# Expert blocks of 128 slots instead of 256, in three runs worked in turn

## The chip, the cores and the metric

The kernel runs on the eight cores of one Trainium2 chip. Each core works on two of the sixteen sequences, with the same program and without talking to the others. The metric is the device time of the slowest core, in microseconds (us).

## The reference, cut to what matters

One layer of a network over 2048 tokens of 1024 numbers per sequence: a mixing half (windowed attention and a gated recurrence, not touched here), then a mixture of experts, then a final norm.

```python
def _hier_moe(h, w_grp, b_grp, w_exp, b_exp, w1, w3, w2):
    t = h.reshape(B * L, D)
    g_logits = (t @ w_grp + b_grp).astype(F32)
    g_prob = softmax(g_logits); g_sel = argmax(g_logits)
    g_w = take_along_axis(g_prob, g_sel)
    e_in = the 4 logits (t @ w_exp + b_exp) of group g_sel
    top_v, top_i = lax.top_k(e_in, 2)
    w_top = softmax(top_v) * g_w
    e_id = g_sel * 4 + top_i                       # 2 of 16 experts
    for e in range(16):
        y = (silu(t @ w1[e]) * (t @ w3[e])) @ w2[e]   # 1024 -> 512 -> 1024
        out = out + gate[:, e] * y
x = x + ga_f * _hier_moe(h, ...)
return _rms(x, norm_final)
```

A core has 2 x 2048 tokens, so 8192 pairs of a token and an expert. How many pairs an expert gets depends on the data.

## The kernel before, in words

Each engine has its own program, written out by hand in order; waits on semaphores (`when`) tie them together, and `claim` makes TensorE wait until a PSUM bank has been read out. No planner is involved. The stages follow each other: p0 to p4 for both sequences (mixing, and in p4 the router), then `dsp` (sorting pairs by expert), `moe` (the experts) and `fin` (adding both experts' results, final norm).

**dsp.** VectorE turns the router's choices into one-hot rows (`Mb`), TensorE counts them by expert (`ne`) and gives each pair its rank in its expert (`C`, L1555). An expert gets `nblk` blocks, at least one; `endb` and `startb` are running sums, and a pair's slot is 256 x its expert's first block plus its rank (L1599). Then sixteen rounds of one-hot products (L1620 to L1623 on VectorE, L1655 on POOL, L1562 on TensorE) turn the map from pairs to slots around: `tok_u` has the token of every slot, `row_u` the row of the result array `ypair` it goes to. An empty slot has an index out of range, and the gather or scatter skips it. `wid_u` (L1624 to L1629, behind the rounds) has the row of the expert's matrices for each block, out of range where block n-2 had the same expert: its buffer then still has the matrices, and nothing is loaded. Meanwhile POOL loads expert 0's matrices (L1647, L1648). The stage ends with rep_pe and rep_dve, which spread a gate vector over all partitions (L1341 to L1352).

**moe.** There are 47 blocks of 256 slots, in the order of the experts, each in two halves of 128. This is the number that the worst routing needs; what is left over at the end is worked like the others, with empty slots. For a block:
- POOL gathers the tokens of both halves (`hblk`, three buffers, L1663), W13 (w1 and w3, 2 MB, L1667) and W2 (1 MB, L1667), two buffers each, and scatters the results (`yst`, four buffers of a half, L1674). All these go through POOL's one queue.
- TensorE turns each half by eight transposes (`turn_h`, L1714); VectorE copies them into `hTb` (L1795).
- TensorE multiplies: `up` (L1722) is 16 matmuls of 128x128 on 128x512 for w1 and 16 for w3. ScalarE takes silu of the first (`sa`, L1776), VectorE multiplies by the second (`ub`, L1814). TensorE turns `ub` (L1748), VectorE copies it to `uTb` (L1804), and `down` (L1732) is 16 matmuls more, which ScalarE evicts to `yst` (L1784).

TensorE's order interleaves blocks n and n-1 (L1737 to L1766): half of `up` w1 of n, transposes of ub of n-1, the rest of `up` w1, half of `down` of n-1, half of `up` w3, `turn_h` of n+1, the rest of `down` of n-1, `turn_h`, the rest of `up` w3. POOL's order in round n (L1691 to L1702): the h gathers of n+2, W2 of n+1 behind `down` of n-1, W13 of n+2 behind `up` of n, the scatters of n-1.

**fin.** For each of 32 tiles SP loads both results and the residual (L1822, L1823), and ScalarE, VectorE and POOL combine them.

Of the kernel before, what the change touches and what calls it, by code (L numbers as in the profile page):

```python
# [22 lines left out]
NBLK = 47  # L23
NF = 5
C_SU, C_IOTA, C_RAMP, C_FIRST, C_P, C_V2 = 0, 128, 256, 272, 276, 277
NDC = 341
# [103 lines left out]
def program(known, NB=2):  # L130
# [3 lines left out]
    with ExitStack() as es:  # L134
# [52 lines left out]
        W13L = [sem("w13_loaded%d" % i, 16) for i in range(2)]  # L187
        W2L = [sem("w2_loaded%d" % i, 16) for i in range(2)]
        HB_ = [sem("h_gathered%d" % i, 16) for i in range(3)]
# [118 lines left out]
        W13 = [A.take("W13_%d" % i, [128, 8192], BF16) for i in range(2)]  # L308
        W2 = [A.take("W2_%d" % i, [128, 4096], BF16) for i in range(2)]
        hblk = [A.take("hblk%d" % i, [128, 2, D], BF16) for i in range(3)]  # L310
        hTb = [A.take("hTb%d" % i, [128, 2, 8, 128], BF16) for i in range(2)]
        sa = [A.take("sa%d" % i, [128, 512], F32) for i in range(2)]
        ub = [A.take("ub%d" % i, [128, 512], BF16) for i in range(2)]
        uTb = A.take("uTb", [128, 2, 4, 128], BF16)
# [20 lines left out]
        tokf = A.take("tokf", [128, 2 * NBLK], F32)  # L335
        v2f = A.take("v2f", [128, 2 * NBLK], F32)
        pad = A.take("pad", [128, 2 * NBLK], F32)
        row_u = A.take("row_u", [128, 2 * NBLK], U32)
        tok_u = A.take("tok_u", [128, 2 * NBLK], U32)
        ohl = [A.take("ohl%d" % i, [128, 4, 128], BF16) for i in range(2)]  # L340
        ohe = A.take("ohe", [128, 4, 2 * NBLK], BF16)
        ohh = [A.take("ohh%d" % i, [128, 4, 2, 2 * NBLK], BF16) for i in range(2)]
# [1203 lines left out]
        def dsp_pe(pe):  # L1546
# [23 lines left out]
        def dsp_dve(dve):  # L1570
# [11 lines left out]
            iota = dspc[:, C_IOTA:C_IOTA + NBLK].rearrange("p (i o) -> p i o", o=1).to_broadcast([128, NBLK, 16])  # L1582
# [7 lines left out]
            ne = bank(3)[:, 0:16].rearrange("p (e o) -> p e o", o=1).to_broadcast([128, 16, 15])  # L1590
            ramp = dspc[:, C_RAMP:C_RAMP + 15].rearrange("p (o m) -> p o m", o=1).to_broadcast([128, 16, 15])
            nxt(e.tensor_tensor(cmp[:, 0:16, 0:15], ne, ramp, ALU.is_gt), "cmp")
# [65 lines left out]
        def h_gather(pool, n, last):  # L1658
            if n >= 3:
                pool.wait_ge(*when(PE, "htr", n - 3, 1))  # L1660
# [45 lines left out]
        def moe_pe(pe):  # L1706
# [30 lines left out]
            for n in range(NBLK + 1):  # L1737
# [21 lines left out]
                if n + 1 < NBLK:  # L1759
                    turn_h(n + 1, 0)  # L1760
# [295 lines left out]
```

## Time and profile before

| | us |
|---|---|
| Median of three runs | 3103.7 (3103.32 to 3113.84) |
| Profiled execution, its own time | 3131.6 |
| its span on the slowest core (core 7) | 3130.0 |
| dsp and moe, from the first counting matmul to the last scatter's issue | 2176.4 to 2873.7 |
| fin, to the end | 2874.9 to 3130.0 |

The spans of the eight cores go from 3079.9 to 3130.0 us. The rows below are from core 7, the times in them from the start of its span. PE is TensorE's matmuls, PEld its loads of the 128x128 operand, DVE VectorE, ACT ScalarE, SP the engine that issues plain transfers. A timeline row has start, length, engine, line, operation, result and operands; `xN` merges N like instructions, and brackets hold the idle time of the engine before the row with what ended it.

### The profile page before, as it was taken

What the parts mean: (1) busy time and instruction counts of PE and PEld (TensorE: products, weight loads), DVE (VectorE), ACT (ScalarE), POOL (GpSimd) and SP (SyncE); (2) the same over time, 40 slices, a digit from 0 to 9 for tenths busy, and PEclk for the clock granted to TensorE, in tenths of its full rate; (3) what the DMA queues carried; (4) which work ended last, traced back from release to release, by engine and by line L of the source; (5) the groups of instructions that cost most, each with busy time, mean ns of one, the idle gap of its engine ahead of it and who ended that gap; (6) DMA issues with size and microseconds to landing.
All of it is one profiled execution on the core that took longest, in us unless ns stands there. A gap on an engine that the chain in (4) does not pass through costs nothing.

```text
span 3130.0 us, 36375 instructions; the slowest of 8 cores (3079.9 to 3130.0 us)
## 1 busy us (share of the span) xinstructions
PE 2204.3 (70%) x12185; PEld 1304.1 (42%) x12185; DVE 1380.9 (44%) x2549; ACT 1227.1 (39%) x2110; POOL 899.0 (29%) x708
## 2 busy tenths in 40 slices
PE   7968876786748765976887574875599989896000
PEld 7964322243434665432333343474344444452000
DVE  0023544447574434344536766434622222222767
ACT  0042544668661326244567864131022222222333
POOL 0001111033335210111204232521344444453443
PEclk9999988798969668988879795866599999998555
DMA  5452899900015006199960002401198789832777
GB/s 158 146 154 92 108 134 141 132 11 11 1 28 212 34 24 211 19 141 137 131 96 11 11 1 66 183 34 54 66 318 265 241 258 337 287 126 82 261 257 265
DMA packets 88166, 410.33 MB, mean 131 GB/s; under 512 B 20653, under 2 KB 21293, under 8 KB 70064
## 3 DMA queue, kind: packets, MB, share of 16 engines
q0 software_dynamic: 44864, 226.66, 33.1%
q1 hardware_dynamic: 43120, 181.35, 17.5%
q8 instruction: 101, 1.65, 0.2%
q14 instruction: 81, 0.66, 0.1%
HBM read 463.07 MB, written 141.56 MB: 193 GB/s over the span
## 4 chain that ended last, share of the span: by engine, by line
PE 53%; DMA 15%; ACT 12%; DVE 11%; issue 8%; POOL 1%; SPq 0%; DVEq 0%; ACTq 0%; POOLq 0%
PE ps L1722 8%; PE ps L677 7%; PE ps L405 5%; DMA W<-wbf,wid_u 5%; PE ps L1732 4%; DMA wqk<-w_qk 4%; DMA yab<-ypair 4%; PE ps L1381 4%; PE ps L1432 3%; PE ps L945 3%; PE ps L1438 3%; PE ps L955 3%; PE ps L718 2%; PE ps L651 2%; PE ps L699 2%
## 5 line engine op out<-in xcount | busy, mean ns | idle before, releaser
L1722 PE MATMUL ps<-W,hTb 128*128 128x512 bf16 x1504 | 364.5, 389 | 42.5 <-DMA W<-wbf,wid_u 34.1
L677 PE MATMUL ps<-hT,wqk 128*128 128x512 bf16 x1024 | 246.9, 397 | 83.5 <-DMA wqk<-w_qk 73.5
L816 DVE SCALAR_TENSOR_TENSOR P<-ps,bias 128x256 f32<-128x256 f32 (+4 forms) x384 | 199.7, 571 | 80.2 <-PE ps L699 64.7
L1722 PEld LDWEIGHTS ps<-W,hTb 128*128 128x128 bf16 x1504 | 144.4, 100 | 211.9 <-issue 68.5
L759 ACT ACTIVATE Pt<-P 128x768 bf16<-128x768 f32 (+2 forms) x192 | 164.1, 875 | 109.4 <-DVE P L816 107.6
L945 PE MATMUL ps<-hT,wq 128*128 128x512 bf16 x768 | 192.0, 409 | 16.1 <-ACT sig L1058 9.5
L1795 DVE COPY hTb<-ps 128x1024 bf16<-128x1024 bf16 x94 | 65.0, 692 | 301.3 <-PE ps L1714 301.3
L677 PEld LDWEIGHTS ps<-hT,wqk 128*128 128x128 bf16 x1024 | 100.1, 101 | 218.9 <-issue 118.9
L1732 PE MATMUL ps<-W,uTb 128*128 128x512 bf16 x752 | 180.2, 383 | 2.6 <-ACT yst L1784 1.4
L405 PE MATMUL ps<-scT,wst 128*128 128x3 f32 x768 | 164.0, 353 | 17.6 <-DMA wst<-w_mod 17.6
L1667 POOL DMA_INDIRECT W<-wbf,wid_u x92 | 91.6, 996 | 293.3 <-PE ps L1714 208.9
L405 PEld LDWEIGHTS ps<-scT,wst 128*128 128x128 f32 x768 | 163.9, 333 | 17.6 <-issue 17.6
L791 DVE TENSOR_TENSOR t<-ps,ropeC_s 128x512 f32<-128x512 f32 x64 | 44.3, 692 | 281.7 <-PE ps L677 238.9
L1784 ACT ACTIVATE yst<-ps 128x512 f32<-128x512 f32 x188 | 102.2, 595 | 166.4 <-PE ps L1732 166.4
L1776 ACT ACTIVATE sa<-ps 128x512 f32<-128x512 f32 x94 | 51.1, 595 | 293.3 <-PE ps L1722 293.3
L624 POOL TENSOR_TENSOR qrot<-t,t 128x512 bf16<-128x512 f32 x32 | 40.5, 1266 | 406.6 <-DVE t L792 406.6
L699 PE MATMUL ps<-qrot,krot 64*128 64x384 bf16 (+3 forms) x448 | 101.2, 326 | 61.1 <-DVE P L816 32.3
L1844 POOL TENSOR_TENSOR yab<-yab,garep 128x1024 f32<-128x1024 f32 x32 | 101.2, 3163 | 145.3 <-DVE yab L1867 145.3
L1307 POOL TENSOR_TENSOR lf<-lf,Mid 128x1024 f32<-128x1024 f32 x32 | 60.2, 1898 | 271.9 <-ACT At L1071 169.2
L1438 PE MATMUL ps<-wr,h 128*128 128x20 f32 x512 | 91.3, 330 | 65.8 <-ACT h L1416 52.7
L500 PE MATMUL ps<-Dm,xst 128*128 128x128 f32 x576 | 82.9, 307 | 68.5 <-DVE Dm L482 57.0
L1454 POOL TENSOR_TENSOR hst<-hs,shrep 128x1024 bf16<-128x1024 f32 x32 | 75.1, 2346 | 184.2 <-DVE hs L1473 149.4
(266 smaller groups left out, 4513.9 us busy)
## 6 DMA issues: line engine op xcount, KB each, us to landing
wbf<-w POOLq DMA_DIRECT2D x48, 1024.0 KB, 28.0
yab<-ypair SPq DMA_DIRECT2D x32, 1024.0 KB, 8.5
wst<-w_mod SPq DMA_DIRECT2D x12, 2048.0 KB, 9.8
bias<-biasg SPq DMA_DIRECT2D x16, 1408.0 KB, 21.9
xst<-x SPq DMA_DIRECT2D x32, 512.0 KB, 5.2
xres<-x SPq DMA_DIRECT2D x32, 512.0 KB, 13.7
x<-xres SPq DMA_DIRECT2D x32, 512.0 KB, 2.8
xt<-x SPq DMA_DIRECT2D x32, 512.0 KB, 9.4
```

Of the source, the lines that this page charges most:

```text
L405: i = pe.e.matmul(pb[:, cc * 8:cc * 8 + 3], wst[j % 2][:, k, cc * 128:(cc + 1) * 128], scT[:, k, :], start=k == 0, stop=k == 7)
L677: i = pe.e.matmul(bank(6 + x), wqk[w][:, k, x * 128:(x + 1) * 128], hT[:, k, tsl], start=k == 0, stop=k == 7)
L699: i = pe.e.matmul(PS[x][:, col - lo:col - lo + n], krot[j % 2][hs, c * 128:(c + 1) * 128], qrot[j % 2][hs, q0:q0 + n], start=True, stop=True)
L759: e.activation(Pt[u % 2][:, lo:hi], P1[p % 2][:, 0:hi - lo], AF.Exp).then_inc(*done(ACT, "ex", b, u, p))
L816: i = e.scalar_tensor_tensor(dst, src, 0.125, bi, ALU.mult, ALU.add)
L945: i = pe.e.matmul(ps[:, j * 512:(j + 1) * 512], w[:, k, c0:c0 + 128], hT[:, k, h * 1024 + j * 512:h * 1024 + (j + 1) * 512], start=k == 0, ...
L1381: o = pe.e.matmul(bank(r), mixT[:, kc, i * 128:(i + 1) * 128], wo[:, kc, nh * 512:(nh + 1) * 512], start=kc == 0, stop=kc == 7)
L1438: i = pe.e.matmul(bank(6 + t % 2)[:, 0:20], h32[t % 3][:, k, :], wr32[:, k, :], start=k == 0, stop=k == 7)
L1722: i = pe.e.matmul(bank(b0 + hf), hTb[n % 2][:, hf, k, :], w, start=k == 0, stop=k == 7)
L1732: i = pe.e.matmul(bank(4 + hf), uTb[:, hf, kc, :], w, start=kc == 0, stop=kc == 3)
L1784: act.e.activation(yst[hb % 4][:, nh * 512:(nh + 1) * 512], bank(4 + hf), AF.Copy).then_inc(*done(ACT, "ys", n - 1, nh, hf))
L1844: pool.e.tensor_tensor(yb, yb, garep2[i // NT][:], ALU.mult).then_inc(*done(POOL, "yga", i))
```

## The change

There are now 79 blocks of 128 slots, which is again what the worst routing needs. The blocks stay sorted by expert, but they are worked in the order 0, 27, 53, 1, 28, 54 and so on: three runs in turn. Step n uses weight buffer n mod 3, and a load is skipped where step n-3, the block before it in its run, had the same expert. `C_ORD` is a constant row with the block of each step; it takes the place of the count row in the one-hot rounds and in the comparison that gives `wid_u`. That computation stands ahead of the slots now, and POOL issues the first three W13 and two W2 ahead of the one-hot rounds. W13 of step n+2 is asked for once `up` of step n-1 is done. There are four buffers of `hblk`, two of `uTb`; the PSUM banks that held two halves now hold two steps (`up`) or the two column halves (`down`).

```diff
-NBLK = 47
+NBLK = 79
+NSTR = 3
...
+            nxt(e.tensor_scalar(nblk[:], bank(3)[:, 0:16], 1.0 / 128.0, None, ALU.mult), "cmp")
...
+            nxt(e.tensor_tensor(full, ne, ramp, ALU.is_gt))
...
+            nxt(e.tensor_tensor(cmp[:], over_i(endb), order, ALU.is_le))
+            nxt(e.reduce_sum(widf[:], cmp[:, :, 0:15], AX.X))
+            nxt(e.tensor_tensor(same[:, NSTR:NBLK], widf[:, NSTR:NBLK], widf[:, 0:NBLK - NSTR], ALU.is_equal))
...
+            nxt(e.tensor_copy(wid_u[:], widf[:]), "wid")
             dve.wait_ge(*when(PE, "dsp", "C"))
...
-            nxt(e.scalar_tensor_tensor(Xs[:], sb, 256.0, C, ALU.mult, ALU.add), "Xs")
+            nxt(e.scalar_tensor_tensor(Xs[:], sb, 128.0, C, ALU.mult, ALU.add), "Xs")
...
-                e.tensor_tensor(ohe[:], over_q(dspc[:, C_IOTA:C_IOTA + 2 * NBLK], 2 * NBLK), over_j(hi_f[:, q], 2 * NBLK), ALU.is_equal)...
+                e.tensor_tensor(ohe[:], over_q(dspc[:, C_ORD:C_ORD + NBLK], NBLK), over_j(hi_f[:, q], NBLK), ALU.is_equal)...
...
-            nxt(e.tensor_tensor(cmp[:], over_i(endb), iota, ALU.is_le))
-            nxt(e.reduce_sum(widf[:], cmp[:, :, 0:15], AX.X))
-            nxt(e.tensor_tensor(same[:, 2:NBLK], widf[:, 2:NBLK], widf[:, 0:NBLK - 2], ALU.is_equal))
...
         def dsp_pool(pool):
...
-            pool.e.dma_start(out=W13[0][:], in_=wbf13_d[0:128, :]).then_inc(*done(W13L[0], 0))
-            pool.e.dma_start(out=W2[0][:], in_=wbf2_d[0:128, :]).then_inc(*done(W2L[0], 0))
+            pool.wait_ge(*when(DVE, "dsp", "wid"))
+            for n in range(NSTR):
+                w_gather(pool, W13, wbf13_d, W13L, n, last)
+            for n in range(2):
+                w_gather(pool, W2, wbf2_d, W2L, n, last)
...
+        def moe_pool(pool, last):
...
+            for n in range(3):
                 h_gather(pool, n, last_tok)
...
+            for n in range(NBLK + 2):
+                if 3 <= n + 2 < NBLK:
+                    pool.wait_ge(*when(PE, "b", n - 1))
+                    w_gather(pool, W13, wbf13_d, W13L, n + 2, last)
+                if 2 <= n + 1 < NBLK:
+                    if n >= 2:
+                        pool.wait_ge(*when(PE, "y", n - 2, 1))
                     w_gather(pool, W2, wbf2_d, W2L, n + 1, last)
...
+                if n + 3 < NBLK:
+                    h_gather(pool, n + 3, last_tok)
+                if n >= 2:
+                    y_scatter(pool, n - 2, last_pair)
...
+            def up(n, base_, b_, ks):
 
                 for k in ks:
...
+                    i = pe.e.matmul(bank(b_ + n % 2), hTb[n % 2][:, k, :], W13[n % NSTR][:, base_ + k * 512:base_ + (k + 1) * 512], start=k == 0, stop=k == 7)
...
             def down(n, nh):
-                claim(pe, [4], (ACT, ("ys", n, nh, 0)))
-                claim(pe, [5], (ACT, ("ys", n, nh, 1)))
+                claim(pe, [4 + nh], (ACT, ("ys", n, nh)))
                 for kc in range(4):
...
+                    i = pe.e.matmul(bank(4 + nh), uTb[n % 2][:, kc, :], W2[n % NSTR][:, o:o + 512], start=kc == 0, stop=kc == 3)
...
+            turn_h(0)
             for n in range(NBLK + 1):
                 if n < NBLK:
+                    pe.wait_ge(*when(W13L[n % NSTR], n))
+                    pe.wait_ge(*when(DVE, "hTb", n))
+                    claim(pe, [n % 2], (ACT, ("sa", n)))
+                    up(n, 0, 0, range(8)).then_inc(*done(PE, "a", n))
                 if n >= 1:
+                    pe.wait_ge(*when(DVE, "u", n - 1))
                     claim(pe, [6], (DVE, ("uTb", n - 1)))
+                    for kc in range(4):
+                        i = pe.e.transpose(tr(6)[:, kc * 128:(kc + 1) * 128], ub[(n - 1) % 2][:, kc * 128:(kc + 1) * 128], ident16[:])
                     i.then_inc(*done(PE, "utr", n - 1))
                 if n < NBLK:
+                    claim(pe, [2 + n % 2], (DVE, ("u", n)))
+                    up(n, 4096, 2, range(0, 4))
                 if n >= 1:
                     pe.wait_ge(*when(DVE, "uTb", n - 1))
+                    pe.wait_ge(*when(W2L[(n - 1) % NSTR], n - 1))
                     down(n - 1, 0)
                 if n + 1 < NBLK:
+                    turn_h(n + 1)
                 if n >= 1:
                     down(n - 1, 1)
                 if n < NBLK:
                     up(n, 4096, 2, range(4, 8)).then_inc(*done(PE, "b", n))
```

ScalarE's and VectorE's programs for `moe` follow with one half where they had two; each buffer of `sa`, `ub`, `hTb` and `uTb` alternates with the step.

## Rows read from the trace of the kernel before

**Rows 1.** The page's chain that ended last, shares of the span by line.
```profile
PE ps L1722 8%; PE ps L677 7%; PE ps L405 5%; DMA W<-wbf,wid_u 5%; PE ps L1732 4%; DMA wqk<-w_qk 4%; DMA yab<-ypair 4%; PE ps L1381 4%; PE ps L1432 3%; PE ps L945 3%; PE ps L1438 3%; PE ps L955 3%; PE ps L718 2%; PE ps L651 2%; PE ps L699 2%
```

**Rows 2.** Windows: us, busy PE, PEld, DVE, ACT, POOL; granted clock, DMA share, GB/s.
```profile
2265.00:2861.00 596.00, 552.56 (x3287) 276.60 (x3284) 152.93 (x228) 149.95 (x276) 270.83 (x269) 0.98 0.73 242
...
2600.00:2650.00 50.00, 44.39 (x261) 22.00 (x259) 12.75 (x19) 11.66 (x22) 23.99 (x24) 0.97 0.99 344
2800.00:2850.00 50.00, 50.00 (x308) 25.34 (x307) 14.85 (x23) 13.10 (x25) 24.62 (x25) 1.00 0.03 1
```

**Rows 3.** Line L1804: lengths in ns (least, median, most), first and last start.
```profile
L1804 DVE COPY uTb<-ps x47: 691/692/692, 2264.7 to 2861.2; 128x1024 bf16<-128x1024 bf16 x47
```

**Rows 4.** Timeline of a block in the stretch without transfers.
```profile
2814.40 0.61 PE L1748 MATMUL ps<-ident,ub 128*128 128x128 bf16 x8
...
2814.84 1.89 PE L1722 MATMUL ps<-W,hTb 128*128 128x512 bf16 x8
2815.11 0.69 DVE L1804 COPY uTb<-ps 128x1024 bf16<-128x1024 bf16 x1 [0.86 <-PE ps L1748]
...
2816.57 1.89 PE L1732 MATMUL ps<-W,uTb 128*128 128x512 bf16 x8
...
2826.85 0.69 DVE L1804 COPY uTb<-ps 128x1024 bf16<-128x1024 bf16 x1 [0.86 <-PE ps L1748]
```

**Rows 5.** Timeline of a block whose W came late.
```profile
2479.64 0.69 DVE L1804 COPY uTb<-ps 128x1024 bf16<-128x1024 bf16 x1 [2.02 <-PE ps L1748]
...
2489.24 1.29 DVE L1814 TENSOR_TENSOR ub<-sa,ps 128x512 bf16<-128x512 f32 x2 [1.10 <-PE ps L1722]
...
2492.49 3.57 PE L1722 MATMUL ps<-W,hTb 128*128 128x512 bf16 x8 [3.43 <-DMA W<-wbf,wid_u]
...
2497.02 0.69 DVE L1804 COPY uTb<-ps 128x1024 bf16<-128x1024 bf16 x1 [6.50 <-PE ps L1748]
```

**Rows 6.** Timeline of POOL in the same block.
```profile
2489.82 0.99 POOL L1667 DMA_INDIRECT W<-wbf,wid_u  x1 [1.18 <-PE ps L1722]
2491.08 1.01 POOL L1674 DMA_INDIRECT ypair<-yst,row_u  x1 [0.27 <-issue]
```

**Rows 7.** Line L1722's waits (us, times), and the group of L1814.
```profile
  DMA W<-wbf,wid_u: 34.1, 15
...
L1814 DVE TENSOR_TENSOR ub<-sa,ps 128x512 bf16<-128x512 f32 x94 | 60.4, 684 | 58.8 <-PE ps L1722 58.8
```

**Rows 8.** Timeline of the start of the expert stage.
```profile
2232.67 0.26 DVE L1639 TENSOR_TENSOR tok_u<-tokf,pad 128x94 uint32<-128x94 f32 x1
...
2247.17 1.06 PE L1714 MATMUL ps<-ident,hblk 128*128 128x128 bf16 x8
...
2248.33 0.69 DVE L1795 COPY hTb<-ps 128x1024 bf16<-128x1024 bf16 x1 [0.16 <-PE ps L1714]
...
2249.17 1.01 PE L1714 MATMUL ps<-ident,hblk 128*128 128x128 bf16 x8 [0.94 <-DVE hTb L1795]
...
2251.12 7.57 PE L1722 MATMUL ps<-W,hTb 128*128 128x512 bf16 x24 [0.94 <-DVE hTb L1795]
```

**Rows 9.** Timeline of the last scatter.
```profile
2872.71 0.97 POOL L1674 DMA_INDIRECT ypair<-yst,row_u  x1 [0.27 <-issue]
```

**Rows 10.** Groups by line in the sorting stage: busy us, mean ns; idle before, releaser.
```profile
L1623 DVE TENSOR_SCALAR ohh<-ohe,dspc_s 128x376 bf16<-128x376 bf16 x16 | 13.9, 870 | 0.0
...
L1620 DVE TENSOR_TENSOR ohe<-dspc_s,hi_f 128x376 bf16<-128x376 f32 x16 | 8.7, 546 | 1.9 <-DVE ohh L1623 0.4
...
L1610 DVE MEMSET hblk<- 128x2048 bf16 x3 | 5.3, 1765 | 1.3 <-issue 0.8 <-DVE hi_f L1608 0.6
...
L1624 DVE TENSOR_TENSOR cmp<-endb,dspc_s 128x752 f32<-128x752 f32 x1 | 0.9, 929 | 0.0
...
L1599 DVE SCALAR_TENSOR_TENSOR Xs<-startb,ps 128x512 f32<-128x512 f32 x1 | 0.7, 689 | 3.6 <-PE ps L1555 3.6
```

**Rows 11.** Line L1667: from issue to landing, least, median and most.
```profile
DMA to landing us min/median/max: 2.1/10.1/17.5
```

More of the change, by code:

```diff
@@ L307, in program @@
         A = Arena(nc, "moe", base)
[L308 to L311, printed above, removed]
+        W13 = [A.take("W13_%d" % i, [128, 8192], BF16) for i in range(NSTR)]
+        W2 = [A.take("W2_%d" % i, [128, 4096], BF16) for i in range(NSTR)]
+        hblk = [A.take("hblk%d" % i, [128, D], BF16) for i in range(4)]
+        hTb = [A.take("hTb%d" % i, [128, 8, 128], BF16) for i in range(2)]
         sa = [A.take("sa%d" % i, [128, 512], F32) for i in range(2)]
         ub = [A.take("ub%d" % i, [128, 512], BF16) for i in range(2)]
-        uTb = A.take("uTb", [128, 2, 4, 128], BF16)
+        uTb = [A.take("uTb%d" % i, [128, 4, 128], BF16) for i in range(2)]
         yst = [A.take("yst%d" % i, [128, D], F32) for i in range(4)]
@@ L1658, in h_gather @@
+                pool.e.tensor_tensor(two(ohh[q4 % 2][:, :, 1, :]), two(ohe[:]), v2, ALU.mult).then_inc(*done(POOL, "oht", q4))
+            return last
         def h_gather(pool, n, last):
-            if n >= 3:
-                pool.wait_ge(*when(PE, "htr", n - 3, 1))
-            for hf in range(2):
-                hb = 2 * n + hf
-                pool.e.indirect_dma_start(out=hblk[n % 3][:, hf, :], out_offset=None, in_=h_d, in_offset=bass.IndirectOffsetOnAxis(ap=tok_u[:, hb:hb + 1], axis=0), bounds_check=last, oob_is_err=False).then_inc(*done(HB_[n % 3], n, hf))
+            if n >= 4:
+                pool.wait_ge(*when(PE, "htr", n - 4))
@@ L1669, in y_scatter @@
         def y_scatter(pool, n, last):
[L1671 to L1687 removed]
+            pool.wait_ge(*when(ACT, "ys", n, 1))
@@ L1707, in moe_pe, with turn_h @@
             tr = lambda i_: bank(i_).bitcast(BF16)
[L1708 to L1712 removed]
+            def turn_h(n):
+                pe.wait_ge(*when(HB_[n % 4], n))
+                claim(pe, [7], (DVE, ("hTb", n)))
                 for k in range(8):
[L1714 to L1715 removed]
@@ L1717, in up @@
-            def up(n, base_, b0, ks):
+                    i = pe.e.transpose(tr(7)[:, k * 128:(k + 1) * 128], hblk[n % 4][:, k * 128:(k + 1) * 128], ident16[:])
+                i.then_inc(*done(PE, "htr", n))
+            def up(n, base_, b_, ks):
                 for k in ks:
-                    w = W13[n % 2][:, base_ + k * 512:base_ + (k + 1) * 512]
-                    for hf in range(2):
-                        i = pe.e.matmul(bank(b0 + hf), hTb[n % 2][:, hf, k, :], w, start=k == 0, stop=k == 7)
+                    i = pe.e.matmul(bank(b_ + n % 2), hTb[n % 2][:, k, :], W13[n % NSTR][:, base_ + k * 512:base_ + (k + 1) * 512], start=k == 0, stop=k == 7)
@@ L1826, in fin_sp @@
             enter(sp, "moe")
-            for hb in range(2 * NBLK - 4, 2 * NBLK):
-                sp.wait_ge(*when(YS[hb % 4], hb))
+            for n in range(NBLK - 4, NBLK):
+                sp.wait_ge(*when(YS[n % 4], n))
             for i in range(NF - 1):
```

169 lines of the change are left out of this document (57 added, 112 removed).

## The prediction

> **What bounds the kernel now.** I read the slices first, then the chain of waits, then the expert stage alone. The chain gives the expert stage's matmuls (lines 1722 and 1732) 8% and 4% of the span and the landing of expert matrices another 5% [rows 1]; no other transfer on it that the change touches is as large. In the stage's own stretch, from the first to the last copy into uTb [rows 3], TensorE is busy 552.6 of 596 us and 242 GB/s move [rows 2]: TensorE bounds it, with gaps. What a gap is shows in two blocks. Where nothing is transferred (2800 to 2850 us, 1 GB/s), TensorE is busy all the time at a granted clock of 1.00, which is the 2.4 GHz level [rows 2], and one block of 256 slots follows another in 2826.85 - 2815.11 = 11.74 us [rows 4]. Where a second expert matrix is due right after a first, the step from one uTb copy to the next takes 2497.02 - 2479.64 = 17.38 us: a wait of 3.43 us for W, then eight matmuls in 3.57 us that take 1.89 in the undisturbed block [rows 4, 5], so the clock fell to its lower level as well. Over the stage the 46 steps take 2861.2 - 2264.7 = 596.4 us [rows 3], and 46 x 11.74 = 540.0; 56.4 us are such gaps. Waits for W itself are 34.1 of them [rows 7].
>
> **The change part by part.** The sum is made against the profiled execution: 3131.6 us, a span of 3130.0 and 1.6 around it. That is 27.9 above the median of 3103.7; nothing in the gap is touched, so the same saving is taken off the median.
>
> *Fewer slots.* 94 halves of 128 become 79 blocks of 128. A half has the same 24 matmuls and 12 transposes as a new block, with the same operand shapes, so a new step costs half an old one, 5.87 us, if nothing new waits. 78 steps between the first and the last uTb copy are 457.9 us instead of 540.0: **-82**.
>
> *New waits inside a step.* The multiply into ub takes 0.68 us [rows 7] after the last up matmul; ahead of its transposes TensorE still has eight matmuls, 2816.57 - 2814.84 = 1.73 us [rows 4]: hidden. The copy into uTb is tighter, because the up matmuls behind the transposes go from eight to four. Eight transposes take 2814.84 - 2814.40 = 0.44 us to issue and the copy starts 0.27 later [rows 4]; with four it starts 0.22 + 0.27 = 0.49 us after the first. A copy of half the size is not in the trace: it takes between half of 0.69 and all of it. From the end of a copy to the matmul that waits for it are 2249.17 - 2248.33 - 0.69 = 0.15 us [rows 8]. So `down` may start 0.99 to 1.33 us after the first transpose, and TensorE is through with four transposes and four matmuls at 0.22 + 0.865 = 1.09. The wait is 0 to 0.25 us a step, 0 to 19 us in all. Most of a copy's time goes with its size, so I take 0.05 a step: **+4**. TensorE has the turned h in time: two half passes, 1.73 us, lie behind it against a copy of 0.69. PSUM banks are no longer shared by the two halves of `down`, so ScalarE's evictions have a whole step.
>
> *Weight loads.* The reference's routing of core 7's two sequences gives 290, 376, 344, 318, 642, 562, 774, 638, 658, 507, 428, 501, 508, 494, 531 and 621 pairs per expert. Before, that is 40 real blocks; a buffer is kept if block n-2 had the same expert, and that leaves 32 loads of W13 and W2 (3.15 MB together): each expert of two or more blocks is loaded twice, in adjacent blocks. After, it is 71 real blocks in three runs, and a buffer is kept if step n-3 had the same expert: 17 loads, at steps 0, 1, 2, 9, 10, 14, 18, 25, 26, 27, 36, 41, 43, 54, 55, 67 and 69. The first three are issued before the one-hot loop, 40 us or more ahead of their use, and are hidden. A block's h and y are 128 x 6 KB = 0.79 MB a step. A lone load has two steps, 11.74 us, from its issue to its use, as now, but with 0.26 + 0.52 MB around it instead of twice that and a W2 ahead. In [rows 5] two blocks with a pair, 2 x 3.15 + 2 x 1.57 = 9.4 MB, took their 23.5 us and 5.6 more, 0.32 MB/us; the fullest window moves 0.344 [rows 2]. From the issue of a pair's first W13 to the use of its second W2 the new order has 4.5 steps, 26.4 us, for 9.4 MB: 27.4 to 29.3 us, late by 1 to 3. I take 2 each for 9-10 and 54-55. The three in a row (25, 26, 27) have 5.5 steps, 32.3 us, for 13.4 MB, which take 39 to 42: late by 7 to 10, I take 9 and 2 for the clock. Gaps fall from 56.4 to **15** (bounds: none, and 14 loads x the 5.64 us that the old second load cost, 79): **-41**.
>
> The Trainium skill (DMA: Bandwidth & Descriptors, section Bandwidth) puts a core at about 358 GB/s when its HBM neighbour streams too. The fullest window here has 344, near it. By 358 the pairs would fit and the three be late by 5 us, and the gaps would be 5 instead of 15.
>
> *POOL.* Per step it issues W13, W2, one h gather and one y scatter, each 1.0 us with 0.27 between them [rows 6]: 4 x 1.27 = 5.1 us in a step of 5.87, where now it is 6 x 1.27 = 7.6 in 11.74. It waits first for the previous step's last up matmul, and starts some 0.7 us behind it (its issue at 2489.82, where VectorE, released by the same matmul, starts ub at 2489.24 [rows 5, 6]). So an iteration ends 5.8 us into the step, and where it is late the next one starts without the 0.7. The other waits at its queue (down, the turned h, the evicted y) are for work of a step earlier, so nothing stands behind them. It fits, with little to spare; cost 0.
>
> *Ahead of the stage.* The matrix indices are now computed before the slots. The comparison over 79 x 16 instead of 47 x 16 elements at 0.93/752 us an element [rows 10] is 1.6 us, the sum after it about 1.5, four small ones 0.3 each: 4.3, in the place of a 3.6 us wait of VectorE for TensorE [rows 10], and the finer comparison of counts adds 0.7: slots 1.4 us later. Behind the loop the old six instructions go, 2.1 us net of TensorE's last matmuls. In the loop, L1620 and L1623 (0.55 and 0.87 us, 16 times) shrink with 316/376 elements: 3.6 at most, I take 3. Clearing hblk, three times 1.76 us, has a third fewer bytes: 1.4 with its gaps. Together **-5** (0 to -8). POOL's five early gathers, 6.3 us, are done before the one-hot loop needs it.
>
> *Head and tail.* From the token rows (2232.9) TensorE first builds the gate rows until 2247.2, then turned two halves and waited for each copy, up to 2251.1 [rows 8]; now one turn, -2. From there to the first uTb copy were 13.6 us, 24 matmuls in 7.57 at first, where 24 x 0.216 = 5.2 would do: 2.4 us of low clock. One block instead of two halves needs 5.2 + 2.4 + 0.9 for transposes and the copy's release, 8.6: -5. At the end, from the last uTb copy (2861.2) to the end of the last scatter's issue (2873.7) [rows 3, 9] were 12.5 us, with sixteen matmuls, four evictions and two scatters; with eight, two and one, and banks of their own, about 6.5: -6. **-13**. What follows is not touched.
>
> Sum: -82 + 4 - 41 - 5 - 13 = -137. The profiled time would be 2995, the median **2966 us**.
>
> **The rivals.** (1) *Each load still stalls.* A lone load has as long as before, and POOL is fuller. Then 14 x 5.64 = 79 instead of 15: 3030. For it: 15 waits for W over 31 loads [rows 7]. Against it: they fall on second loads, and the new traffic, 17 x 3.15 + 71 x 0.79 = 109 MB in 480 us, is 0.23 MB/us against 0.24 now, without doubled loads. (2) *The uTb copy is not covered.* With 0.4 us a step, more than the bound above because a stalled matmul queue restarts late, 31 instead of 4: 2993. For it: the margin is 0.1 us at best. Against it: a matmul that waited started 0.15 us behind the copy [rows 8]. (3) *POOL's queue sets the pace, and it gets slower.* If a transfer of the indirect kind held its queue for the 2.1 us that the quickest takes from issue to landing [rows 11], a step of four would take 8.4 us, 78 of them 655 instead of 477: 3144, slower. It decides from (596.4 + 18) / 78 = 7.9 us a step, 1.97 an issue. Against it: in the blocks without transfers six issues would take 12.6 us that way and the block takes 11.74 [rows 4], and issues follow each other in 1.27 [rows 6]. The Trainium skill (DMA: Bandwidth & Descriptors, section Anatomy of one DMA) gives each such transfer about 2.0 us fixed beside its bytes at 436 GB/s; taken one after the other that is 8.0 + 3.1 us a step. The trace disagrees with that reading: 282 transfers and 144 MB would need 894 us and take some 620.
>
> **How the numbers follow.** Forecast 0.62 (2940 to 2985: gaps 0 to 30, the step's wait 0 to 10, ahead of the stage 0 to -8), (2) 0.18, (1) 0.12, (3) 0.04; 0.04 is left for something that none of these names. Within 0.5%, 15 us, is about what a measurement of this kernel can't tell from no change. The range goes from 2935 (no gaps, no new wait, 18 and more on head, tail and indices) over (2) with the upper half of the gaps to 3015; (1) and (3) lie outside. Faster 0.95, same 0.02, slower 0.03.
>
> **What would show it.** The step between uTb copies in a stretch without loads: 5.87 to 5.95 us; 6.2 or more is (2), 8 is (3), and then POOL is busy to the end of each step. Waits for W: a few, at steps 10, 26, 27 and 55; if at nearly each of the 14 loads, (1). The first up matmul some 7 us earlier. The prediction is wrong if the stage from first to last uTb copy takes over 510 us, or if the final stage, here left as it is, grows.

## The result and the profile after

The kernel takes 3045.6 us in the median of four runs (3018.2 to 3084.0), against 3108.8 for the one before in the same comparison. The ratio is 0.973, 95% interval [0.967, 0.978]: faster, by about 85 us. I had forecast 2966 and a range that ended at 3015; even the quickest run lies above it. Two of the four runs, 3018.2 and 3025.2, stand behind the ratio; the other two, 3065.9 and 3084.0, are left out as over 1.5% above the quickest, although no core has a lower granted clock in them (0.825 to 0.834 over the span, against 0.827 to 0.840), so what lengthened them may be the lateness told below.

The profiled execution takes 3018.2 us (its span 3016.6), 113 less than the profiled one of before. The slowest core is now core 3, not core 7. The line that answers to [rows 3], for cores 7, 3 and 1 in this order (lengths of a copy in ns, first and last start in us):

```profile
L1790 DVE COPY uTb<-ps x79: 424/425/426, 2250.8 to 2735.4; 128x512 bf16<-128x512 bf16 x79
...
L1790 DVE COPY uTb<-ps x79: 423/425/426, 2249.4 to 2771.7; 128x512 bf16<-128x512 bf16 x79
...
L1790 DVE COPY uTb<-ps x79: 423/425/426, 2229.9 to 2765.2; 128x512 bf16<-128x512 bf16 x79
```

From first to last copy ("the stage" from here on) core 7 takes 484.6 us, near what the sum made (78 steps of 5.87, 4 for the new wait and 15 for gaps are 477). Core 3 takes 522.3 and core 1 535.3, past the 510 that I had named as the sign of being wrong. By core:

| stage, us | 0 | 1 | 2 | 3 | 4 | 5 | 6 | 7 |
|---|---|---|---|---|---|---|---|---|
| before | 600.7 | 580.9 | 585.6 | 589.9 | 593.8 | 586.3 | 585.2 | 596.4 |
| after | 522.6 | 535.3 | 496.6 | 522.3 | 480.7 | 484.1 | 478.6 | 484.6 |

Four cores came out near the forecast, and the four of the other half of the chip take 12 to 51 us more than core 7. The windows of the stage (us, busy PE, PEld, DVE, ACT, POOL; granted clock, DMA share, GB/s), core 7 and then core 1, say that it is neither the clock nor traffic: both have a granted clock of 1.00, the 2.4 GHz level, and core 1 moves less a second than core 7, and far less than the 242 GB/s of [rows 2].

```profile
2251.00:2735.00 484.00, 468.88 (x2789) 227.97 (x2788) 139.79 (x233) 139.38 (x234) 306.88 (x305) 1.00 0.57 195
...
2230.00:2765.00 535.00, 479.47 (x2792) 223.62 (x2789) 137.44 (x233) 139.35 (x234) 307.17 (x305) 1.00 0.54 182
```

TensorE's waits in the stage (us in total, times, longest), two lines of core 1 and then two of core 7:

```profile
PE ps L1721 <- DVE hTb L1782: 25.4, 29, 2.4
PE ps L1742 <- DVE ub L1798: 21.8, 40, 1.1
...
PE ps L1721 <- DMA W<-wbf,wid_u: 8.6, 6, 4.8
PE ps L1728 <- DMA W<-wbf,wid_u: 1.0, 1, 1.0
```

Core 7 waits for W seven times, 9.6 us where [rows 7] had 34.1. Core 1 waits for VectorE, 47.2 us; on core 7 these two lines come to 1.9. The difference in the stage is 50.7. VectorE does no more work on core 1 (137 us against 140), so it must be released later. A step of core 4 shows how it should be (start, length, engine, line, operation; the bracket holds the idle time before and its releaser):

```profile
2401.45 0.39 PE L1742 MATMUL ps<-ident,ub 128*128 128x128 bf16 x4
...
2401.94 0.42 DVE L1790 COPY uTb<-ps 128x512 bf16<-128x512 bf16 x1 [1.19 <-PE ps L1742]
2402.72 1.02 PE L1728 MATMUL ps<-W,uTb 128*128 128x512 bf16 x4
2403.58 0.61 PE L1715 MATMUL ps<-ident,hblk 128*128 128x128 bf16 x8
2404.30 0.69 DVE L1782 COPY hTb<-ps 128x1024 bf16<-128x1024 bf16 x1 [1.93 <-PE ps L1715]
...
2407.98 0.42 DVE L1790 COPY uTb<-ps 128x512 bf16<-128x512 bf16 x1 [1.19 <-PE ps L1742]
```

The step is 6.04 us. Each copy starts 0.1 us behind the end of its transposes. On core 1, at the same time:

```profile
2401.36 1.02 POOL L1681 DMA_INDIRECT W<-wbf,wid_u  x1 [2.17 <-PE ps L1721]
2402.66 0.99 POOL L1681 DMA_INDIRECT W<-wbf,wid_u  x1 [0.27 <-issue]
...
2403.92 1.00 POOL L1677 DMA_INDIRECT hblk<-h,tok_u  x1 [0.27 <-issue]
2405.03 0.61 PE L1715 MATMUL ps<-ident,hblk 128*128 128x128 bf16 x8
2405.19 1.02 POOL L1686 DMA_INDIRECT ypair<-yst,row_u  x1 [0.27 <-issue]
2405.35 0.60 ACT L1771 ACTIVATE yst<-ps 128x512 f32<-128x512 f32 x1 [1.54 <-PE ps L1728]
2405.48 1.03 PE L1728 MATMUL ps<-W,uTb 128*128 128x512 bf16 x4
...
2407.45 0.69 DVE L1782 COPY hTb<-ps 128x1024 bf16<-128x1024 bf16 x1 [3.63 <-PE ps L1721]
2407.50 0.60 ACT L1771 ACTIVATE yst<-ps 128x512 f32<-128x512 f32 x1 [1.55 <-PE ps L1721]
...
2408.28 1.89 PE L1721 MATMUL ps<-W,hTb 128*128 128x512 bf16 x8 [0.91 <-DVE hTb L1782]
2410.50 0.42 DVE L1790 COPY uTb<-ps 128x512 bf16<-128x512 bf16 x1 [1.77 <-PE ps L1742]
```

The transposes of h end at 2405.64 and the copy starts at 2407.45, 1.8 us late, with VectorE idle for 3.6. The second half of `down` ends at 2406.51, and its eviction on ScalarE starts at 2407.50. Two signals of TensorE, given almost 0.9 us apart, come to two engines together, 2.3 us after POOL began the last of four issues in an unbroken row. The other way, from VectorE to TensorE, nothing is late: the copy ends at 2408.14 and the matmul starts 0.14 later. The bracket gives line 1721 as releaser, which is only the last thing that the trace saw end.

Counted over the stage, with a signal called late where its consumer was idle and began over 0.35 us behind TensorE's end (transposes of h and ub, and `down`), by how many issues of POOL, under 1.45 us apart, stood directly in a row when it was given:

| late, of all | 1st issue | 2nd | 3rd | 4th | more | all, with those by no issue |
|---|---|---|---|---|---|---|
| after, cores 0, 1, 3 | 16/184 | 2/122 | 53/279 | 172/252 | 13/13 | 299/939 |
| after, cores 4, 5, 7 | | | | | | 12/948 |

In this kernel a signal given behind a fourth issue in a row is late in two cases of three, one behind a second hardly ever, and only on one half of the chip. How late: over cores 0 to 3 the late ones begin 0.9 us behind TensorE's end in the median and 5.15 at most, where 0.1 is usual, and they come out 0.4 to 2.7 us after the start of the latest issue (5% to 95% of them, median 1.4).

The trace itself is incomplete on these cores. Each of POOL's gathers and scatters raises its semaphore in 16 steps: on cores 4 to 7 the trace has 5026 to 5049 of the 5056 records of that, on cores 0 to 3 only 2305 to 2425. In the kernel before cores 4 to 7 have 4507 to 4512 of 4512, two plain transfers included, and cores 0 to 3 have 2998 to 3372. In all runs here a core with ten or more late signals lacks 17% or more of these records, and a core that lacks under 2% has three late signals at most. So recording the trace is a rival as the cause, and no run compares with and without it.

The last stage (`fin`, not touched) also differs: on core 7 it moved 265 GB/s before and 294 after. Its window, columns as above, before and then after:

```profile
2890.00:3120.00 230.00, 0.00 (x0) 0.00 (x0) 162.48 (x119) 77.39 (x124) 98.01 (x31) 0.50 0.79 265
```

```profile
2760.00:2970.00 210.00, 0.00 (x0) 0.00 (x0) 168.08 (x125) 77.74 (x127) 95.66 (x30) 0.50 0.84 294
```

### The profile page after: what moved, and what is told of

It is laid out like the page before. It is cut to its first block, busy times and chain, and to the rows that moved or that the text cites. A ratio compares the mean times of both kernels' runs of the same rounds, so it can differ in the third digit from the quotient of the medians.

```text
span 3016.6 us, 35476 instructions; the slowest of 8 cores (2942.4 to 3016.6 us)
## 1 busy us (share of the span) xinstructions
PE 2128.7 (71%) x11645; PEld 1249.5 (41%) x11645; DVE 1361.9 (45%) x2553; ACT 1212.4 (40%) x2065; POOL 932.8 (31%) x742
## 4 chain that ended last, share of the span: by engine, by line
PE 55%; ACT 13%; DVE 12%; DMA 10%; issue 9%; POOL 0%; another core or an unknown queue 0%; SPq 0%; DVEq 0%; ACTq 0%; POOLq 0%
PE ps L1721 8%; PE ps L678 7%; PE ps L406 5%; PE ps L1728 5%; DMA wqk<-w_qk 4%; PE ps L1382 4%; DMA yab<-ypair 4%; PE ps L1433 3%; PE ps L956 3%; PE ps L1439 3%; PE ps L946 3%; PE ps L719 2%; PE ps L652 2%; PE ps L700 2%; DVE ost L1865 2%
## 5 line engine op out<-in xcount | busy, mean ns | idle before, releaser
L1721 PE MATMUL ps<-W,hTb 128*128 128x512 bf16 x1264 | 307.1, 383 | 16.7 <-DVE hTb L1782 14.4
L1681 POOL DMA_INDIRECT W<-wbf,wid_u x158 | 159.1, 1007 | 228.7 <-PE ps L1721 141.5
L946 PE MATMUL ps<-hT,wq 128*128 128x512 bf16 x768 | 194.7, 413 | 14.3 <-ACT sig L1059 8.0
L1771 ACT ACTIVATE yst<-ps 128x512 f32<-128x512 f32 x158 | 93.9, 597 | 250.7 <-PE ps L1728 125.9
L1721 PEld LDWEIGHTS ps<-W,hTb 128*128 128x128 bf16 x1264 | 119.2, 98 | 155.8 <-issue 34.5
L1728 PE MATMUL ps<-W,uTb 128*128 128x512 bf16 x632 | 162.6, 380 | 16.3 <-issue 12.6
L1782 DVE COPY hTb<-ps 128x1024 bf16<-128x1024 bf16 x79 | 54.6, 692 | 194.1 <-PE ps L1715 126.2
L1417 ACT ACTIVATE h<-ps,modT,A_f 128x128 f32<-128x128 f32 x128 | 48.2, 457 | 195.2 <-PE ps L1433 195.2
```

The lines of the kernel that those rows point to most:

```text
L946: i = pe.e.matmul(ps[:, j * 512:(j + 1) * 512], w[:, k, c0:c0 + 128], hT[:, k, h * 1024 + j * 512:h * 1024 + (j + 1) * 512], start=k == 0, ...
L1681: pool.e.indirect_dma_start(out=dst[n % NSTR][:], out_offset=None, in_=src, in_offset=bass.IndirectOffsetOnAxis(ap=wid_u[:, n:n + 1], axis ...
L1721: i = pe.e.matmul(bank(b_ + n % 2), hTb[n % 2][:, k, :], W13[n % NSTR][:, base_ + k * 512:base_ + (k + 1) * 512], start=k == 0, stop=k == 7)
L1728: i = pe.e.matmul(bank(4 + nh), uTb[n % 2][:, kc, :], W2[n % NSTR][:, o:o + 512], start=kc == 0, stop=kc == 3)
```

## The experiments

They ran on three chips, with runs of the kernel before on each: e1, e2, e3 and e6 on chip 14; the changed kernel unedited, e5, e7 and e8 on chip 5; e10, e13, e1b and the timed e8 on chip 6. On chip 5 the longer half was cores 0 to 3, on chips 14 and 6 cores 4 to 7; "longer half" means that half. Of these three the changed kernel itself ran on chip 5 alone, so what an edit does on the other two is read against the other half of the chip and from the traces. Most have one or two executions, so the stage by core says more than the time.

**The same kernel on another chip.** No edit.

> The changed kernel unchanged, as the measure for the others of this call. The first four runs held TensorE's signals late on cores 4 to 7 and not on 0 to 3, the comparison of before and after the other way round. Theory A: one group of four cores has steps of 6.03 us and a stage of 470 to 485 us, the other 495 to 540 with 20 to 45% of the signals behind the second transposes and behind down late; the run 3010 to 3030 us.

3028.4 us against 3099.5 before. Stage on cores 0 to 3: 520.6, 545.3, 509.8, 526.4; on the others 483.6 to 491.7. Late on cores 0, 1 and 3: 12/178, 1/117, 43/272 and 168/251 by first to fourth issue. The effect comes back in the same places.

**Is it the data of the transfers?** Three kernels keep every issue and take the data away, by indices past the end of the table, which are skipped: of tokens and results, of the matrices, of both.

```diff
-nxt(e.tensor_tensor(row_u[:], tokf[:], pad[:], ALU.add))          # e2, e13; tok_u likewise
+nxt(e.tensor_scalar(row_u[:], tokf[:], 65536.0, None, ALU.add))
-nxt(e.scalar_tensor_tensor(widf[:, NSTR:NBLK], same[:, NSTR:NBLK], 65536.0, widf[:, NSTR:NBLK], ALU.mult, ALU.add))   # e10, e13
+nxt(e.tensor_scalar(widf[:, NSTR:NBLK], widf[:, NSTR:NBLK], 65536.0, None, ALU.add))
```

> The changed kernel with every index of the h gathers and y scatters out of range, so that POOL issues as many transfers as before but h and y move no data (the last stage reads the residual in place of the results, the experts work on zeros). The stage's traffic falls to the 17 weight loads. Theory A1 (the issue of an indirect transfer as such holds TensorE's signals on cores 0 to 3): 30% or so of the signals behind an issue are still late there, and the stage still takes 495 to 535 us on them. Theory A2 (only a transfer that moves data holds them): hardly any late signals, the stage at 465 to 480 us on all cores. Theory B (TensorE itself is slower there): late signals or not, steps of 6.6 us stay on core 1.

> The changed kernel with the weight indices of steps 3 and on out of range: four issues in a step as before, h and y move their data, but no weight load after the first three moves any (all steps work with the first three experts' matrices). Against the run without those issues, whose stage is 462 to 467 us on all cores, only the issues themselves are added. Theory A3 (a burst of issues holds TensorE's signals, whatever they move): on the four affected cores 20 to 45% of the signals behind the turned h and behind down are late and the stage takes 490 to 540 us; on the other four 465 to 475. Theory D (the data of the weight loads holds them): no late signals, the stage 460 to 475 on all cores.

> The changed kernel with all indices out of range from step 3 on: four issues in a step and no data (the experts work on zeros, the last stage reads the residual in place of the results). Theory A3: late signals and steps of 6.3 to 6.7 us on the affected four cores all the same, stage 490 to 540 there and 468 to 475 on the other four. If moving data is a part of it (h and y behind two more issues), the late signals go and all cores are at 468 to 475.

The first took 3104.6 and 3106.8 us. In the profiled execution, 3104.6, cores 4 to 7 had a granted clock of 0.77 over the whole span against 0.83, so their stage (506.4 to 537.6) says little; but in the other all cores had 0.83, and core 7 took 3105.1 all the same. Cores 0 to 3 had a stage of 471.3 to 472.2, and late signals stood on the others. The two others: 3014.3 and 3068.6. The uTb line of e10 on cores 0 and 7, then of e13 on core 5:

```profile
L1790 DVE COPY uTb<-ps x79: 424/425/426, 2250.8 to 2722.1; 128x512 bf16<-128x512 bf16 x79
...
L1790 DVE COPY uTb<-ps x79: 424/425/426, 2243.2 to 2769.8; 128x512 bf16<-128x512 bf16 x79
```

```profile
L1790 DVE COPY uTb<-ps x79: 424/425/426, 2247.8 to 2829.7; 128x512 bf16<-128x512 bf16 x79
```

With no matrices loaded the good half takes 471.3 to 471.5, which is 78 steps of 6.04 and no gap: on these cores loads cost the 14 us that core 7 showed, no more. The longer half takes 489.3 to 526.6, and with no data at all 516.9 to 581.9, more than the 490 to 540 expected; why it is longer without data is open. The issues do it, not the bytes; but a skipped transfer raises its semaphore in 16 steps too (5056 records of 5056 on core 1 of e13), so the issue and these steps are not told apart, here or below. By position, e10 has 33/317 late behind a third and 139/215 behind a fourth issue, e13 64/215 and 190/264.

**Fewer issues a step.** Without the y scatters (three a step), and without the gathers of W once the first are in (two a step); both leave those results out.

```diff
-if n >= 2: y_scatter(pool, n - 2, last_pair)          # e3
-w_gather(pool, W13, wbf13_d, W13L, n + 2, last)       # e7
-if 2 <= n + 1 < NBLK:
+if n + 1 == 2:
```

> The changed kernel without the scatters of the results (neither issued nor waited for; the last stage reads the residual in their place): three issues of POOL in a step instead of four. Theory A: the late signals that follow a scatter go, those that follow an h gather stay; the stage on cores 0 to 3 falls from 497 to 535 us to 480 to 505, on cores 4 to 7 it stays at 478 to 485. Theory B: cores 0 to 3 stay at 495 to 535.

> The changed kernel without the weight gathers of steps 3 and on (not issued, not waited for; all steps work with the matrices of the first three): two issues of POOL in a step instead of four, the same h and y. Theory A3 (what holds the signals is a burst of POOL issues, one behind the other; TensorE's signals get through when the burst is over): no late signals or few on the group that has them, the stage 465 to 480 us on all cores (78 x 6.03 = 470). Theory A4 (each h gather and y scatter holds signals by itself): late signals stay behind them and the stage is 490 or more on four cores.

e3: 3000.5 us (and 3077.7 with a granted clock of 0.78 over the span on cores 4 to 7); stage on the longer half of the first 498.8, 508.3, 472.0 and 476.3, so two of its four cores are free of it; on cores 4 and 5 the copy of h is late in 71 to 73 of 79 steps, since the third issue now falls on it (102 of 349 behind a third). e7: 2958.4 us; core 1, of the half that was longer with the changed kernel itself on the same chip (545.3):

```profile
L1791 DVE COPY uTb<-ps x79: 424/425/426, 2234.5 to 2700.4; 128x512 bf16<-128x512 bf16 x79
```

That is 465.9, and all eight cores lie in 461.6 to 467.1. Late signals: 22 of 947 on cores 0, 1 and 3, against 287 of 941 in the changed kernel itself there. As e10 left the longer half long with the same data gone, though on chip 6, it is the issues of these gathers that make it long. Whether it is the number in a row, the number a step or the place of the gathers in the row was not separated. The step is 5.93 us here instead of 6.03; with the gathers went TensorE's wait for W2, the last of three that stand ahead of `down`, but that this is the reason is not shown.

**More cover, by TensorE's order.** Four up matmuls are moved between transposes of ub and `down`, and h is turned ahead of the second half of `up`, so that TensorE has 16 matmuls of work (3.5 us) between the turned h and its first use where it had eight, and four matmuls, a turn and eight more (3.2 us) behind the transposes of ub where it had four.

```diff
-up(n, 0, 0, range(8)); [transposes of ub]; up(n, 4096, 2, range(0, 4)); down(n-1, 0); turn_h(n+1); down(n-1, 1); up(n, 4096, 2, range(4, 8))
+up(n, 0, 0, range(0, 4)); [transposes of ub]; up(n, 0, 0, range(4, 8)); turn_h(n+1); up(n, 4096, 2, range(8)); down(n-1, 0); down(n-1, 1)
```

> The changed kernel with another order of TensorE's work within a step, nothing else: four up matmuls of w1, the transposes of ub, four of w1, the turn of the next h, eight of w3, all eight matmuls of down. Between a signal of TensorE and the work of its own that needs the answer there are then 2.6 us or more (ub 2.6, uTb 3.0, hTb 3.5), where the changed kernel has 1.7, 0.9 and 1.7. Theory A (on cores 0 to 3 signals of TensorE to VectorE and ScalarE come up to 2 us late when a gather or scatter of POOL has just been issued, and the new step has too little work in between to cover it): the lateness stays in the trace, but the stage from the first to the last uTb copy falls on cores 0 to 3 from 497 to 535 us to 470 to 490, as on cores 4 to 7 (479 to 485 now, also some 10 lower); the whole run takes 2950 to 2985 us. Theory B (cores 0 to 3 are slowed in TensorE's own work or by their transfers): cores 0 to 3 stay at 495 or more, the run at 3010 to 3030.

> The order of TensorE's work with 2.6 us of cover and more, four issues of POOL as in the changed kernel, now to be compared with the changed kernel's stage of 510 to 545 us on cores 0 to 3. Theory A3: holds longer than the cover remain, so the stage on the affected four is 485 to 510, on the other four 458 to 468; the run 2965 to 3000 us.

3002.6 and 3002.4 us, so the 2950 to 2985 expected of e1 were missed. Good half 459.6 to 468.3, a step of 5.85: the 0.16 us that the new wait cost are gone. Longer half 486.8 to 512.5, where I expected 470 to 490 at first; that is some 20 to 30 less than the 509.8 to 545.3 of the changed kernel itself, though on other chips. The held signals stay (160 of 474 of those behind transposes in e1b). TensorE's waits on core 5 of e1b:

```profile
PE ps L1721 <- DVE hTb L1781: 26.8, 16, 2.9
PE ps L1742 <- DVE ub L1797: 6.8, 8, 2.4
```

Core 1 of the same run has neither line. Even 3.5 us of cover is not enough for a signal given in the middle of a long row: in one step on core 5 the transposes of h end at 2502.78, behind the fifth of seven issues that begin without a pause from 2497.24 to 2504.88, and the copy starts at 2506.92, 4.1 us late. Such rows of five and more stand on this half, where POOL falls behind its step; on core 1 most are of three.

**The two parts of the change, each by itself.** Old blocks of 256 slots in two runs with a buffer each; and new blocks of 128 in the plain order of experts.

```diff
-one-hot and index comparison with block number h                                    # e6, on the kernel before
+... with 2 * (h // 4 + np.array([0, 24])[h // 2 % 2]) + h % 2
-dspc[:, C_ORD:C_ORD + NBLK] = (n // 3 + np.array([0, 27, 53])[n % 3])[None]         # e5
+dspc[:, C_ORD:C_ORD + NBLK] = n[None]
```

> The kernel before with its 47 blocks of 256 slots worked in two runs in turn (0, 24, 1, 25, ...), two buffers as before: the change's order without its block size. Loads of expert matrices fall from 32 to some 18. If the waits for weights and the clock they cost are what the order takes away, the stage falls from 581 to 601 us by 30 to 50 us, to 545 to 560 (46 steps of 11.74 are 540), and the run to 3055 to 3080. Late signals on cores 0 to 3 should cost little here, since a step of 256 slots has twice the work behind each signal: at most 10 us more on them than on cores 4 to 7. If loads were not what made the gaps, the stage stays above 580.

> The changed kernel with the blocks in sorted order (0, 1, 2, ...) on the same three buffers: an expert's matrices are loaded again for each of its first three blocks, some 46 loads instead of 17. 46 x 3.15 + 71 x 0.79 = 201 MB at 0.32 to 0.34 MB/us need 590 to 630 us. If the three runs matter because they take loads away, the stage takes 590 to 650 us on all cores, waits for W stand at most steps, and the run takes 3090 to 3150, no faster than the kernel before. If the order is of no matter, the stage stays at 480 to 535.

e6 takes 3198.5 us (the other execution 3201.2), slower than before, where I expected 3055 to 3080. That is core 5 alone: its stage is 688.4, on the others 545.5 to 593.5. Core 1 waits 1.9 us for W where it waited 18.9, and its stage is 545.5 for 580.9 (46 x 11.74 would be 540). TensorE's largest wait on core 5 and one block there:

```profile
PE ps L1735 <- ACT yst L1787: 108.6, 43, 3.1
```

```profile
2562.98 0.99 POOL L1677 DMA_INDIRECT ypair<-yst,row_u  x1 [0.27 <-issue]
...
2564.24 1.04 POOL L1666 DMA_INDIRECT hblk<-h,tok_u  x1 [0.27 <-issue]
2565.55 1.02 POOL L1666 DMA_INDIRECT hblk<-h,tok_u  x1 [0.27 <-issue]
2569.10 1.09 ACT L1787 ACTIVATE yst<-ps 128x512 f32<-128x512 f32 x2 [4.11 <-PE ps L1717]
2570.33 1.89 PE L1735 MATMUL ps<-W,uTb 128*128 128x512 bf16 x8 [2.82 <-ACT yst L1787]
```

Two scatters and two gathers in a row, and the eviction of `down`'s result begins 3.6 us behind the last issue's start; TensorE waits 2.8 us for the bank. So the old blocks have it too; I had given it 10 us at most. The row is the one that the kernel before has in the same place (below), so why the evictions are later on this core of this chip is not shown. e5 takes 3180.6 us (the other execution 3201.8), with a stage of 650 to 672 on all cores: waits for W on core 7, its window (columns as above):

```profile
PE ps L1721 <- DMA W<-wbf,wid_u: 126.7, 37, 6.1
```

```profile
2300.00:2900.00 600.00, 474.79 (x2546) 220.02 (x2544) 128.04 (x213) 126.93 (x213) 282.69 (x281) 0.90 0.88 293
```

Small blocks in expert order load an expert's matrices again for each of three buffers, and 293 GB/s move in this window at a granted clock of 0.90. I expected 590 to 650: right way, too small. Fewer slots alone lose; the runs are what makes them pay.

**Three issues a step, and the cover.** W13 and W2 lie in one array and come by one gather, in five runs with five buffers, with the order of e1.

```diff
-w_gather(pool, W13, wbf13_d, W13L, n + 2, last); w_gather(pool, W2, wbf2_d, W2L, n + 1, last); h_gather(pool, n + 3, last_tok)
+h_gather(pool, n + 4, last_tok); pool.wait_ge(*when(PE, "y", n - 1, 1)); w_gather(pool, WA, wbf_d, W13L, n + 4, last)
```

> The order of TensorE's work with more cover, and w1, w3 and w2 of an expert as one row, gathered by one transfer into one of five buffers, in five runs (0, 16, 32, 48, 64 and on): three issues of POOL in a step, the weight issue behind the previous step's down. Theory A3: late signals on the affected four cores become fewer, the stage there falls below that of the same order with four issues (487 to 509 us) to 465 to 485; on the other four it is 458 to 470 (78 x 5.85 = 456). The run takes 2940 to 2965 us. If each issue holds signals by itself, the affected four stay at 480 or more and the run at 2965 to 3000.

> The same order with one weight issue a step from five buffers, against the kernel before over three rounds. From one run: 2966 us, stage 456 to 479. Theory A3: 2950 to 2980 us, a ratio of 0.95 to 0.96.

On chip 5 2965.8 us for the 3028.4 of the changed kernel itself, stage 456.1 to 478.6 on all cores. Timed on chip 6: median 2958.1 (2952.7 to 2973.9), ratio to the kernel before 0.947 [0.938, 0.956], stage 455.0 to 468.8. The kernel before spread from 3113.3 to 3270.0 in its seven runs there, so that ratio is put down as unclear, though every run of e8 lies below every one of these. Late signals behind transposes on the longer half of chip 6: 29 of 474, against 160 of 474 for the order alone (e1b, same chip) and 143 of 632 in the changed kernel (cores 0 to 3). On chip 5 they are more: 118 of some 630 on cores 0 to 3, nearly all on cores 2 and 3 and 103 of them behind the second issue of a row of three (W, the scatter, and 0.8 us after the signal the gather of h). So the place in the row does not settle it, and three issues a step are not free of it; there the cover has to do its part. In TensorE's waits on core 5 on chip 6 the line for hTb is gone, and the longest is for the matrices:

```profile
PE ps L1714 <- DMA WA<-wbf,wid_u: 5.5, 3, 2.5
PE ps L1735 <- DVE ub L1789: 0.9, 2, 0.5
```

This version is below the kernel before and the changed one on either chip where they can be compared. The order alone left the longer half at 491 to 513 on chip 6, so what freed most of it is in the issues; how much is their number, the wait between them or the five runs was not separated.

## Why the prediction was wrong

**Fewer slots: right.** The undisturbed step is 6.03 to 6.04 us, of which 5.87 is half an old block and 0.16 the new wait.

**New waits inside a step: this step failed.** On the undisturbed cores it was mis-sized within its bound: `down` starts 0.36 us behind the uTb copy (2402.36 to 2402.72), where I took 0.15 from a matmul with one wait ahead of it [rows 8]. That makes 12.5 us instead of 4. On the other four cores the premise failed: that VectorE and ScalarE start 0.1 to 0.27 us behind TensorE in any step, as core 7 showed [rows 4]. That is where the 12 to 51 us are: on core 1 waits of 47.2 us for turned h and ub, both of which I had called hidden behind 1.73 us of work. I read one core, and the sign was there on others. Before, cores 1 and 3 have 49 of 282 signals behind transposes late, by 0.4 to 0.5 us in the median, which 1.73 us of cover hide, and 34 of 368 behind `down`, up to 2.2 us; on core 7 one or two of each. One block of core 1 of the kernel before, and TensorE's wait for this eviction on core 1, then on core 7:

```profile
2364.02 1.00 POOL L1667 DMA_INDIRECT W<-wbf,wid_u  x1 [1.18 <-PE ps L1722]
2365.28 1.01 POOL L1674 DMA_INDIRECT ypair<-yst,row_u  x1 [0.27 <-issue]
...
2366.57 0.99 POOL L1674 DMA_INDIRECT ypair<-yst,row_u  x1 [0.27 <-issue]
2367.71 1.89 PE L1732 MATMUL ps<-W,uTb 128*128 128x512 bf16 x8
2367.83 1.05 POOL L1663 DMA_INDIRECT hblk<-h,tok_u  x1 [0.27 <-issue]
...
2369.15 1.02 POOL L1663 DMA_INDIRECT hblk<-h,tok_u  x1 [0.27 <-issue]
...
2371.46 1.09 ACT L1784 ACTIVATE yst<-ps 128x512 f32<-128x512 f32 x2 [2.35 <-remote]
```

```profile
PE ps L1732 <- ACT yst L1784: 7.0, 9, 1.4
...
PE ps L1732 <- ACT yst L1784: 1.4, 1, 1.4
```

The half of `down` ends at 2369.60 and its eviction starts 1.9 us later. So the rows were there already, five issues long in 42 of the 47 blocks. The change brings a row of four in nearly every step of 6 us in place of one of five in a block of 11.7 or more, and more signals fall into it: on cores 0 to 3, 143 of 632 behind transposes instead of some 56 of 552, by 1.4 us in the median and up to 5.15. The cover of turned h and ub is as long as before, eight matmuls; that of the uTb copy was halved, but it cost core 1 only 1.7 us.

**POOL at no cost: wrong, though not as rival (3) had it.** Its queue keeps up: 4 x 1.27 us in the step, and steps of 6.03 on core 7. What I weighed was whether it ends in time, not what its issues without a pause do to the signals of others.

**Weight loads: right.** Core 7's gaps are 484.6 - 78 x 6.03 = 14.3 us (forecast 15), its waits for W fall at the uses of steps 9, 10, 27, 54, 55 and 69, nearly those that I had named; rival (1) is refuted. The page's chain by line after the change, of core 3: W is no longer among its lines as in [rows 1].

```profile
PE ps L1721 8%; PE ps L678 7%; PE ps L406 5%; PE ps L1728 5%; DMA wqk<-w_qk 4%; PE ps L1382 4%; DMA yab<-ypair 4%; PE ps L1433 3%; PE ps L956 3%; PE ps L1439 3%; PE ps L946 3%; PE ps L719 2%; PE ps L652 2%; PE ps L700 2%; DVE ost L1865 2%
```

**Rival (2)** was nearest in kind: a copy that is not covered. Its price was 0.4 us a step on every core; core 1 paid (535.3 - 484.6) / 78 = 0.65 more than core 7, half of it for the copy of h, which I had called safe. On core 7 the copy was not covered either, at 0.16 us a step instead of the rival's 0.4.

**Ahead, head and tail: right.** The timeline of core 7's start:

```profile
2225.78 0.24 DVE L1642 TENSOR_TENSOR tok_u<-tokf,pad 128x79 uint32<-128x79 f32 x1
...
2240.11 1.06 PE L1715 MATMUL ps<-ident,hblk 128*128 128x128 bf16 x8
2241.28 0.69 DVE L1782 COPY hTb<-ps 128x1024 bf16<-128x1024 bf16 x1 [0.16 <-PE ps L1715]
2242.11 3.15 PE L1721 MATMUL ps<-W,hTb 128*128 128x512 bf16 x7 [0.94 <-DVE hTb L1782]
```

From the counting to the token rows 50.8 us instead of 56.3 (-5.5, forecast -5); from there to the first uTb copy 25.0 for 32.0 (-7, forecast -7); from the last copy to the end of the last scatter's issue 5.1 for 12.5 [rows 3, 9] (-7.4, forecast -6).

**From the profile to the runs: a second step that failed.** Against the profiled execution the sum missed by 23 us (2995 for 3018.2), in the place just told. I then took the same saving off the median. But the profiled execution of before stood 28 us above its runs, and the one after 3.5 below the mean of the two that stand behind the ratio. Core 7 of before spent 268.8 us behind its last copy against 242 on the quickest core, and 237.4 after, of which only 7.4 are the tail. A loss of this size in the profiled execution alone would explain the 28; that is argued, not shown. It was also luck for core 7: it ended at 2972.8, some 20 below the 2993 that the sum gives its span, because its last stage, which I had left as it was, became 24 us shorter.

## What to carry to other kernels

Look at how many transfers a queue issues directly one after another and which signals are given meanwhile, and not only whether the queue is done in time: rows of four in every step cost 12 to 51 us here that no busy share shows, while rows of five in blocks twice as long had cost core 1 some 6. More cover by itself left the longer half 20 us and more behind the other; with fewer issues beside it (e8) 22 us were left on two cores at most and next to nothing on others. Read a signal's delay on several cores of both halves before taking it as a constant. Sorting in interleaved runs is worth it when blocks get small: without it (e5) the same blocks needed 650 to 672 us instead of 479 to 535.

## What was not expected of the hardware

On four of the eight cores (0 to 3 in the comparison and on chip 5, 4 to 7 on chips 14 and 6) many of TensorE's signals to VectorE and ScalarE are held while POOL issues three or more indirect transfers without a pause; several can come out together, in the changed kernel 0.4 to 2.7 us after the start of the latest issue, on core 5 of e6 as late as 3.6. Transfers that move nothing do it too. Signals towards TensorE were not late: where it waited for turned h or ub on cores 0 to 3 of the changed kernel, 150 times, it started 0.15 us behind VectorE's end. Why only one half of a chip has it, whether recording the trace has a part in it, and where in the path of the issues the signals are held, is open; nothing was run that tells. That the trace lacks half of the semaphore records of POOL's transfers on just those cores makes the recording a rival to be tested first.
